# A decoder block on eight cores: weight loading, group order and the seam to attention are changed

### Which function is being tuned?

```python
h = rmsnorm(x, norm1_g)                      # x: (2, 8192, 1024) float32
u, q, k, v, gl = split(h @ w_in)             # 512 | 512 | 512 | 512 | 2048 columns
ya = causal_multiscale_pool(u) @ w_branch_a
q = rmsnorm(q per head half); k = rmsnorm(k per head half)
yb = differential_attention(q, k, v, lam) @ w_branch_b     # 4 heads, causal, ALiBi
x = x + (sigmoid(gates) * (ya, yb) summed) @ w_out
x = x + square(relu(rmsnorm(x, norm2_g) @ w_ff1)) @ w_ff2
```

### What does the change do?

The three projection weights (values, keys, queries: 2 MB each in float32) are loaded as they are through SyncE's queue, into space that later holds keys and values, and cast on chip: ScalarE casts the value and key weights and half of the query weights, VectorE the other half. The wait that held group 1's input behind the key weights is gone. TensorE does matmuls on a constant tile ("warm"), before and between the first statistics. Groups 0 and 1 are written out: group 0's values, then its keys, with the casts between them. The squares and scales of groups 3, 4, 5 and 15 move. Group 15 begins with a value piece where it began with its query piece. At the seam, the score tiles' banks swap, and the first score tile, the first Exp and the first value product each wait only for what they read.

```diff
         add("wld", 2)
+        add("warm", 64)
         for c in range(4):
             sq(0, c)
+            add("warm", 28, c)
             age()
         age()
         age()
+        add("warm", 28)
+        for c in range(4):
+            add("wcast", 0, c, "act")
         for kc in range(8):
             scale(0, kc)
+        for r in range(4):
+            val(0, r)
+            add("wcast", 1, r, "act")
+        for h in range(4):
+            key(0, h)
+            age()
+            sq(1, h)
+        age()
+        age()
+        for kc in range(8):
+            scale(1, kc)
+        done = 0
+        for i in range(8):
+            if i % 2 == 0:
+                val(1, i // 2)
+            else:
+                key(1, i // 2)
+            age()
+            if i < 2:
+                add("wcast", 2, i, "act")
+            if i == 2:
+                add("wcast", 2, 2, "dve")
+                add("wcast", 2, 3, "dve")
+            if 1 <= i < 5:
+                sq(2, i - 1)
+            if i == 4:
+                key(0, None)
+        for _ in range(4):
+            scale(2, done)
+            done += 1
+        key(1, None)
+        for _ in range(4):
+            scale(2, done)
+            done += 1
+        add("late_consts")
-        for g in range(NG):
+        for g in range(2, NG):
...
             if g == NG - 1:
-                ps = [ps[8]] + [ps[i] for i in (1, 0, 3, 2, 5, 4, 7, 6)]
+                ps = [ps[i] for i in (0, 1, 8, 3, 2, 5, 4, 7, 6)]
-            if g == 0:
-                sq_at = {4 + c: [(1, c)] for c in range(4)}
-            elif g == 1:
-                sq_at = {1 + c: [(2, c)] for c in range(4)}
-                sc_at = {7: (2, 4), 8: (2, 4)}
-            elif g == 2:
-                sq_at = {c: [(3, c)] for c in range(4)}
-                sq_at.update({4 + c: [(4, c)] for c in range(4)})
-                sc_at = {5: (3, 2), 6: (3, 2), 7: (3, 2), 8: (3, 2)}
+            if g == 2:
+                sq_at = {0: [(3, 0), (3, 1)], 1: [(3, 2), (3, 3)], 5: [(4, 0)], 6: [(4, 1)], 7: [(4, 2)], 8: [(4, 3)]}
+                sc_at = {4: (3, 2), 5: (3, 2), 6: (3, 1), 7: (3, 1), 8: (3, 2)}
+            elif g == 3:
+                sq_at = {3 + c: [(5, c)] for c in range(4)}
+                sc_at = {2: (4, 1), 3: (4, 2), 4: (4, 1), 5: (4, 2), 6: (4, 1), 7: (4, 1)}
...
             elif g == 13:
+                sq_at = {7: [(15, 0)], 8: [(15, 1)]}
             elif g == 14:
-                sq_at = {c: [(15, c)] for c in range(4)}
-                sc_at = {5: (15, 2), 6: (15, 2), 7: (15, 2), 8: (15, 2)}
+                sq_at = {0: [(15, 2)], 1: [(15, 3)]}
+                sc_at = {4: (15, 1), 5: (15, 2), 6: (15, 1), 7: (15, 2), 8: (15, 2)}
...
+        stgv = [view(KV0 + (5 + 2 * i) * GB, [8, 512], F32) for i in range(3)]
# SyncE
-                        elif g == 1 and c == 0:
-                            e.wait_ge(w_in[1][1], 16)
+                elif k == "wld":
+                    i = st[1]
+                    for c in range(4):
+                        e.dma_start(out=stgv[i][:, 2 * c:2 * c + 2, :], in_=w_qkv[i * 128:(i + 1) * 128, c * 1024:(c + 1) * 1024].rearrange("p (k c) -> p k c", c=512)
+                                    ).then_inc(w_in[i][c], 16)
# ScalarE (VectorE: tensor_copy in the same form)
+                elif k == "wcast" and st[3] == "act":
+                    i, c, _ = st[1:]
+                    e.wait_ge(w_in[i][c], 16)
+                    e.activation(out=wm[i][:, 2 * c:2 * c + 2, :], in_=stgv[i][:, 2 * c:2 * c + 2, :], func=AF.Copy).then_inc(wc_a, 1)
                 elif k == "attention":
                     e.wait_ge(ht_ok, NH)
-                    e.wait_ge(kq_ok, NP)
                     e.wait_ge(bias_in, 16)
# GpSimd
-                    for c in range(4):
-                        e.dma_start(out=wm[i][:, 2 * c:2 * c + 2, :], in_=w_qkv[i * 128:(i + 1) * 128, c * 1024:(c + 1) * 1024].rearrange("p (k c) -> p k c", c=512)
-                                    ).then_inc(w_in[i][c], 16)
# TensorE
+                if k == "warm":
+                    if len(st) > 2:
+                        e.wait_ge(x_in[0][st[2]], 16)
+                    else:
+                        e.wait_ge(ones_ok, 1)
+                    for _ in range(st[1]):
+                        e.matmul(bank(7)[:, 0:128], lhsT=ones, rhs=ones, start=True, stop=True)
...
-                elif k == "attention":
-                    e.wait_ge(v_ok, 64)
-                    e.wait_ge(kq_ok, NP)
-                    e.wait_ge(ht_ok, NH)
-                    e.wait_ge(ln_k, NP)
                 elif k == "qk":
-                    sp = t % 2
+                    sp = (t + 1) % 2
+                    if t == 0:
+                        e.wait_ge(kq_ok, NP - 2)
+                        e.wait_ge(ln_k, NP - 1)
+                    elif t == 1:
+                        e.wait_ge(kq_ok, NP)
...
+                    if t == 0:
+                        e.wait_ge(v_ok, 64)
```

More of the change, by code:

```diff
@@ L213, in project @@
             ps += [("k", None)]
-            if g == 0:
-                ps = [("v", r) for r in range(4)] + [("k", r) for r in range(4)]
-            if g == 1:
-                ps = ps[:4] + [("q0",)] + ps[4:]
             if g == NG - 1:
-                ps = [ps[8]] + [ps[i] for i in (1, 0, 3, 2, 5, 4, 7, 6)]
+                ps = [ps[i] for i in (0, 1, 8, 3, 2, 5, 4, 7, 6)]
             sq_at, sc_at = {}, {}
-            if g == 0:
-                sq_at = {4 + c: [(1, c)] for c in range(4)}
-            elif g == 1:
-                sq_at = {1 + c: [(2, c)] for c in range(4)}
-                sc_at = {7: (2, 4), 8: (2, 4)}
-            elif g == 2:
-                sq_at = {c: [(3, c)] for c in range(4)}
-                sq_at.update({4 + c: [(4, c)] for c in range(4)})
-                sc_at = {5: (3, 2), 6: (3, 2), 7: (3, 2), 8: (3, 2)}
+            if g == 2:
[4 more added lines that the diff above has]
+                sc_at = {2: (4, 1), 3: (4, 2), 4: (4, 1), 5: (4, 2), 6: (4, 1), 7: (4, 1)}
             elif g < 13:
@@ L245, in project @@
             for p in ps:
-                if p[0] == "q0":
-                    key(0, None)
-                    continue
                 if p[0] == "v":
@@ L273, in project @@
                 i += 1
[L274 to L279, removed]
         flush(0)
@@ L748, in build_nc @@
         y_out = [sem(f"y_out{i}") for i in range(4)]
-        warm, ones_ok = sem("warm"), sem("ones_ok")
+        warm, ones_ok, wc_a, wc_d = sem("warm"), sem("ones_ok"), sem("wc_a"), sem("wc_d")
         sq_x, r_mm, ln_x, rs_x, ht_ok = (sem(n) for n in ("sq_x", "r_mm", "ln_x", "rs_x", "ht_ok"))
@@ L1185, in pool_program @@
                 k = st[0]
[L1186 to L1193, removed]
-                    for c in range(4):
-                        e.dma_start(out=wm[i][:, 2 * c:2 * c + 2, :], in_=w_qkv[i * 128:(i + 1) * 128, c * 1024:(c + 1) * 1024].rearrange("p (k c) -> p k c", c=512)
-                                    ).then_inc(w_in[i][c], 16)
+                if k == "wld" and st[1] == 0:
+                    e.dma_start(out=cstv, in_=cst).then_inc(cst_in, 16)
                 elif k == "precast_early":
@@ L1262, in dve_program @@
                                                op0=ALU.mult, op1=ALU.mult).then_inc(ht_ok, 1)
+                elif k == "wcast" and st[3] == "dve":
+                    i, c, _ = st[1:]
+                    e.wait_ge(w_in[i][c], 16)
+                    e.tensor_copy(out=wm[i][:, 2 * c:2 * c + 2, :], in_=stgv[i][:, 2 * c:2 * c + 2, :]).then_inc(wc_d, 1)
                 elif k == "v":
@@ L1486, in pe_program @@
                 k = st[0]
-                if k == "rmm":
+                if k == "warm":
[5 more added lines that the diff above has]
+                        e.matmul(bank(7)[:, 0:128], lhsT=ones, rhs=ones, start=True, stop=True)
+                elif k == "rmm":
                     q = st[1]
@@ L1509, in pe_program @@
                         if vn == 0 and kc % 2 == 0:
-                            e.wait_ge(w_in[0][kc // 2], 16)
+                            e.wait_ge(wc_a, kc // 2 + 1)
                         if r == 0:
@@ L1524, in pe_program @@
                             if p == 0 and kc % 2 == 0:
-                                e.wait_ge(w_in[1][kc // 2], 16)
+                                e.wait_ge(wc_a, kc // 2 + 5)
                             ins = e.matmul(bank(bi), lhsT=wk[:, kc, h * 128:(h + 1) * 128], rhs=hTs[g % 2][:, kc, :], start=(kc == 0), stop=(kc == 7))
@@ L1528, in pe_program @@
                         if g == 0:
-                            for c in range(4):
-                                e.wait_ge(w_in[2][c], 16)
+                            e.wait_ge(wc_a, 10)
+                            e.wait_ge(wc_d, 2)
                         for hh in range(4):
@@ L1585, in pe_program @@
                             wait_ev(e, j.before)
+                        elif j.num == 0:
```

(1 more changed line is left out.)

### What did one profiled run look like?

One profiled execution on the slowest core, in us unless ns is written; L12 is line 12 of the kernel. 1 busy time (PEld: TensorE's weight loads), 2 busy tenths in 40 slices (PEclk: granted clock), 3 DMA queues, 4 the chain that ended last, 5 costly groups with the idle time before them and its releaser, 6 DMA issues.

```text
span 1621.5 us, 32665 instructions; the slowest of 8 cores (1611.0 to 1621.5 us)
## 1 busy us (share of the span) xinstructions
PE 1532.5 (95%) x11586; PEld 941.0 (58%) x11720; DVE 602.0 (37%) x1117; ACT 959.0 (59%) x1216; POOL 76.9 (5%) x134
## 2 busy tenths in 40 slices
PE   5899999989999999999999998979999999999999
PEld 1345555558888887777777776534444444444444
DVE  2455666530242432221322335545452251341321
ACT  3577777669999999998888886623141140230220
POOL 1000000000100000000100001001100000000000
PEclk9899999999999999999999999999999999999999
DMA  9556574235654305333562127465470201302002
GB/s 202 140 129 174 142 166 118 66 87 84 93 99 73 80 15 125 79 79 98 156 178 79 40 92 237 146 225 166 132 271 27 103 27 53 104 1 78 26 21 72
DMA packets 61786, 173.78 MB, mean 107 GB/s; under 512 B 22704, under 2 KB 23344, under 8 KB 59824
## 3 DMA queue, kind: packets, MB, share of 16 engines
q1 hardware_dynamic: 53648, 133.69, 26.9%
q0 software_dynamic: 7984, 37.98, 13.6%
HBM read 178.70 MB, written 48.89 MB: 140 GB/s over the span
## 4 chain that ended last, share of the span: by engine, by line
PE 88%; ACT 4%; issue 3%; DMA 2%; DVE 2%; another core or an unknown queue 0%; DVEq 0%; SPq 0%; ACTq 0%
PE psum L1560 14%; PE psum L1671 14%; PE psum L1664 14%; PE psum L1577 13%; PE psum L1513 7%; PE psum L1526 7%; PE psum L1620 6%; PE psum L1647 3%; ACT arena L1135 3%; PE psum L1633 3%; PE psum L1533 2%; PE psum L1607 2%; PE psum L1501 2%; DMA arena<-wch 1%; PE psum L1543 1%
## 5 line engine op out<-in xcount | busy, mean ns | idle before, releaser
L1135 ACT ACTIVATE arena<-psum,arena 128x1024 bf16<-128x1024 f32 (+3 forms) x640 | 599.2, 990 | 73.4 <-PE psum L1560 66.7
L1560 PE MATMUL psum<-arena 128*128 128x256 bf16 x2176 | 342.5, 273 | 24.2 <-ACT arena L1135 18.4
L1577 PE MATMUL psum<-arena 128*128 128x129 bf16 x4352 | 350.7, 220 | 8.5 <-DVE arena L1325 7.4
L1577 PEld LDWEIGHTS psum<-arena 128*128 128x128 bf16 x4352 | 296.3, 98 | 30.2 <-issue 12.5
L1560 PEld LDWEIGHTS psum<-arena 128*128 128x128 bf16 x2176 | 196.0, 97 | 119.3 <-issue 38.4
L1180 ACT ACTIVATE arena<-psum 128x512 f32<-128x512 f32 x128 | 75.9, 597 | 318.8 <-PE psum L1664 303.8
L1664 PE MATMUL psum<-arena 128*128 128x512 bf16 x1001 | 222.1, 379 | 1.2
L1671 PE MATMUL psum<-arena 128*128 128x512 bf16 x1004 | 220.6, 379 | 1.1
L1671 PEld LDWEIGHTS psum<-arena 128*128 128x128 bf16 x1024 | 100.2, 98 | 120.8
L1664 PEld LDWEIGHTS psum<-arena 128*128 128x128 bf16 x1024 | 99.7, 98 | 118.0
L1620 PE MATMUL psum<-arena 128*128 128x512 bf16 x512 | 133.8, 382 | 7.9 <-DMA arena<-wch 7.7
(11 more groups left out here) (93 smaller groups left out, 1079.9 us busy)
## 6 DMA issues: line engine op xcount, KB each, us to landing
arena<-xT SPq DMA_DIRECT2D x64, 512.0 KB, 4.7
arena<-wch SPq DMA_DIRECT2D x32, 768.0 KB, 5.7
w_b<-w POOLq DMA_DIRECT2D x32, 512.0 KB, 6.0
arena<-w_b SPq DMA_DIRECT2D x32, 512.0 KB, 10.2
arena<-x1s SPq DMA_DIRECT2D x32, 512.0 KB, 4.2
arena<-xown SPq DMA_DIRECT2D x32, 256.0 KB, 5.7
x1s<-arena POOLq DMA_DIRECT2D x32, 256.0 KB, 5.0
out<-arena SPq DMA_DIRECT2D x15, 512.0 KB, 2.9
```

The source lines that it names most:

```text
L1135: e.activation(out=PT[t % NPT][:, c0:1024], in_=psum[:, 1024 * sp + c0:1024 * (sp + 1)], func=AF.Exp, scale=SCALE, bias=biasv[:, bc:bc + 1 ...
L1560: ins = e.matmul(bank(2 * sp + i // 2)[:, 256 * (i % 2):256 * (i % 2) + 256], lhsT=KTg[g][:, h, r * 128:(r + 1) * 128], rhs=Qz[idx % 2][:, ...
L1577: ins = e.matmul(bank(4 + a // 3)[:, 129 * (a % 3):129 * (a % 3) + 129], lhsT=PT[t % NPT][:, a * 128:(a + 1) * 128], rhs=Vg[g][:, r, h * V ...
```

### What were the times without the change?

| what | value |
|---|---|
| time, median of 3 (lowest to highest) | 1621.35 us (1620.55 to 1621.54) |
| the profiled execution: time, and span of its slowest core | 1623.01 us, 1621.5 us |
| TensorE matmuls busy | 1532.5 us, 95% |
| ScalarE, VectorE, GpSimd busy | 959.0 us (59%), 602.0 us (37%), 76.9 us (5%) |
| chain of work that ended last: TensorE, ScalarE, issue | 88%, 4%, 3% |
| mean granted TensorE clock of that core | 0.991 |

### Did it help?

The kernel needs nearly the same time, 0.31% less.

| what | before | after |
|---|---|---|
| time, median | 1621.35 us | 1617.56 us |
| ratio of the times, with its 95% interval | | 0.9969 (0.9958 to 0.998): 5.0 us less (3.2 to 6.8) |
| the profiled execution: time, and span of its slowest core | 1623.01 us, 1621.5 us | 1615.29 us, 1613.7 us |
| in the profiled execution, mean of eight cores: span | 1615.3 us | 1610.6 us |
| last chunk of group 0's input landed | 16.25 us | 13.12 us |

The 5.0 us are 1621.35 us times (1 - 0.9969); the ratio is that of the mean times of eight executions of each kernel, without one of each that was in the chip's slower state. The kernel is faster, by half of the 10.4 us that were forecast; 1617.56 us lies just above the range. The lower half of the table is worked out from the timelines of all eight cores, because single cores differ by up to 5 us at the first Exp.

The account below looks back on a forecast made before the run. TensorE, working in order through the projection, was taken to be bound by scaled inputs and weights, early gains carrying to the end. Start 6, last group 2 and seam 2.4 sum to 10.4 us: 1611 us, 8 in 10 between 1604 and 1617.

Parts of the forecast that it names:

- Seam: Projection to attention: the first score tile no longer waits for the last key's eviction, so 2.4 us go.
- Last group: Group 15: a value piece first, so only its last two matmuls wait; 1.7 us and some slow clock saved, counted 2 us.
- Groups 2 and 3: Their last scales still stand behind the eviction of the preceding group's last keys; nothing counted.
- Start: First groups of the projection: at 273 GB/s on one queue, inputs land near 10.5 us; 6 us counted.
- way to slower: Start: single queue gives only 174 GB/s, key weights near 39, first key 6 us later, 1623 us; slower had chance 0.03.
- Fillers: Start of the projection: they give the values the full clock, so these end near 26 us instead of 32.7.
- Weights: Start, one queue: value weights land near 18.5 us, key weights near 26; first key piece ends near 28 instead of about 34.4.

### Why the forecast had the direction and twice the size

The main cause of the measured gain is the end of the projection. With the last group's order and the seam changed alone, the kernel took 0.9973 of the time before (4.4 us less, 2.8 to 5.8), and the first attention Exp came 4.2 us earlier. The rest is the start: with the loads, the casts, the fillers and the first groups changed alone, 0.9985 (2.4 us less, 0.8 to 4.2) and 2.7 us. Together they make the first Exp 6.5 us earlier and the time 5.0 us shorter, 3.2 to 6.8. The times alone don't say which part is larger; the steps in the timelines do: 1.7 us in the last group and 2.6 at the seam, against 2.7 at the start.

The forecast was 6 us for the start, 2 for the last group and 2.4 for the seam. These three steps measured 2.7, 1.7 and 2.6, so the start makes 3.3 of the 3.9 us that the first Exp falls short of 10.4. Another 0.5, which is within the spread of the cores, went between the first key matmul and group 14: that took 273.5 us before and 274.0 after. Single cores took 271.2 to 275.6 us there in the kernel before, and the time goes with how long their clock stood at half (1.2 GHz) around the waits for the scales of groups 2 and 3: not at all on one core (271.2), 3.4 us on four (272.5), 10.2 us on three (275.4). This makes most of the 5 us by which single cores differ at the first Exp; what decides it isn't shown. Nor is it shown that any of the 6.5 us is lost again behind the first Exp: the interval of the time, 3.2 to 6.8, holds both.

**Seam, forecast 2.4 us: right.** The forecast was that the first score tile, no longer waiting for the last key's eviction, lets the attention Exp follow the last key's Exp. From the last value matmul to the first Exp it took 4.18 us before and 1.59 after, 2.6 us. About 0.5 is given back at once, because the second score tile still waits for that eviction: the third Exp comes 2.89 us behind the first, where it came 2.37 behind.

**Last group, forecast 2 us: right, 1.7.** The forecast was that a value piece put first takes the scaled chunks one by one and so hides one piece, 1.7 us, with some slow clock saved on top. TensorE waits 2.2 us for the last two chunks where it waited 4.2 (4.45 in the row of core 4, which lacks the record of one matmul), and from the first value eviction of group 13 to the last value matmul it took 55.26 us on every core before and 53.5 after (53.3 to 53.7). The slow clock was not saved: behind the shorter wait too, the granted clock stood at half for 3.4 us on all eight cores. With the end alone changed it stayed full on three cores, and those took 51.97 us.

**Groups 2 and 3, forecast nothing: right.** In both kernels TensorE waits 1.38 us and 1.74 us for the scales there.

**Start, forecast 6 us: wrong, 2.7 us (first key matmul at 30.1 us instead of 32.8).** The step that failed is the landing of the first inputs. The forecast took 273 GB/s, the queue's mean rate over 110 us, for the first 2.1 MB and had them at 10.5 us; they came at 13.1. The rate is right later (292 GB/s over the same stretch after), but the DMA engines, from 4 us on as busy as later, moved 194 to 223 GB/s until 8 us and 251 until 10 (means of eight cores). What makes the beginning slow isn't shown. The forecast had a figure for it, 174 GB/s over the first 10 us before, and used it only for its way to slower. With the weights held back behind the inputs these still landed at 12.35 us, so sharing was about 0.8 us of the 2.6 and the slow beginning 1.8. What the change did win, 3.1 us on the inputs (16.25 to 13.1), comes from taking away the casting load on a second queue beside them: in the kernel before, holding the value weights back until the inputs had landed brought those to 11.97 us and the first key matmul 2.2 us forward, though the value weights came 3.1 us later. The Trainium skill, "DMA: Bandwidth & Descriptors", section "Queues, rings and completion order", says that each DMA engine takes the queues it has work for in turn, packet by packet, and these landings fit that, 16.25 us with two queues at work and 11.97 with one, though they don't show the turns themselves.

**Fillers (matmuls on a constant tile), forecast to let the values run at the full clock: wrong.** They cost about 0.9 us and returned less. The forecast expected the values to end near 26 us; they ended near 30.1. Of these 4.1 us the landing is 2.6. Another 0.8 is that the 28 fillers of the last chunk stand in TensorE's order in front of the row sums: from the last landing to the first scaling it took 4.8 us, without any fillers 3.95, as before. What is left goes to the clock: the granted clock was full (2.4 GHz) from 4 to 7 us on, under the fillers, and fell to half at 21 to 24 us on every core, in the first value piece, whose matmuls come 0.66 us apart, one for each scaled part; it came back 3.4 us later, when three to eight of the following values had run at half. Without fillers the first full clock on record is at 23 to 28 us on six cores (two had 0.81), about when it came back with them, and the first key matmul was at 29.6 us instead of 30.1. With six more fillers ahead of each part of that piece the clock stayed full and the first key came 1.1 us earlier, so the half clock cost 1.1 us or a little more; the three terms come to a bit over 4.1. The Trainium skill, "TensorE: Matmul & The Clock Gate", section "What's actually happening", says that the throttled clock is the default and activity releases it; the trace agrees, with 512-column matmuls 0.43 us apart at half and 0.216 at full. It shows one thing more: the clock that the early fillers had won did not last through the paced first piece to the values that could have used it.

**Weights, forecast at 18.5 us (values) and 26 us (keys), with the first key piece done near 28: not tested by the time.** The value weights landed at 20.0 us. The key weights landed at 26.9 and were cast by about 28, but the values kept TensorE until 30.1.

### What carries over to other kernels?

Take the rate of the first loads from the first microseconds of the trace, not from a mean over a stretch in which the queue was well under way, and look for a second queue beside the load that everything waits for: here it cost 3 to 4 us of 16. A filler matmul belongs in the wait directly ahead of the work it is to speed up, and never in front of a result that another engine waits for. At the seam of two stages, ask of each wait which tile really reads what: here one changed order of pieces and three closer waits were worth 4.3 us at the first Exp, the whole reworked start 2.7.

### What did the runs show that was not expected?

Early in attention TensorE stopped for 0.5 to 4 us on two to six of the eight cores, with no wait that the profile shows, in all five kernels whose attention starts right behind the last values (0.3 to 1.7 us per core on the mean of one execution each, against 0 to 0.15 in the three with the old seam); the cause is open. From 4 to 8 us the DMA engines, at a busy share of 1.0, moved 218 to 223 GB/s on the mean of eight cores (160 to 316 on single cores), and 297 to 315 from 10 to 14 us, at the same share; with the weights held back until the inputs had landed it was 219 and 220 from 4 to 8 us. And the clock stood at half for 3.4 us behind each core's wait in the last group, 2.2 us long, as it had behind one of 4.2 us.
